# Hymba layer on eight cores: w_ada's products turned to row sums on VectorE

## What was changed

c is spread over the partitions as a row of 1024: two diagonals by VectorE, two matmuls with ones, two copies by ScalarE. The host lays three in four of w_ada's tiles with the output channel on the partitions and c's index along the row, and VectorE multiplies each by that row and sums along it in one instruction; the fourth kind, the scale of the odd channel tiles, stays as it was and is summed by TensorE in 8 matmuls per quarter. Shift and scale now come for one channel tile at a time. Squares of x get a room of their own each, and VectorE adds three pairs before TensorE sums them. The constants land ahead of x, and two weight pieces between the halves of w_ada's first quarter. Late in the kernel the second head's query split goes ahead of the mask and the memory's output, the second head's scores ahead of the next pair's keys, and the copies of the next pair's values go from steps 1 and 3 of a head to 5 and 7.

```diff
-    BY_VECTOR = KT - 2
+
+    BY_VECTOR = 3
...
+    later = buf["spare"][:, :, NB:]
+    c_row, c_diag = later[:, 2 * KT - 2:, :], later[:, KT:KT + 2, :]
+
+    def square_at(k):
+        return later[:, k, :]
+
+    def mods_after(k):
+
+        return k // 2 * 5 + (5 if k % 2 else 2)
...
-            sp.wait_ge(ada_done, b)
+            sp.wait_ge(mod_step, mods_after(2 * b - 1))
...
-        load_x(0)
-        load_x(1)
-        for name, dst in (("cols", cols), ("const", const), ("fcols", fcols), ("resets", resets), ("w_gates", wg_land)):
-            sp.dma_start(dst[tuple(slice(None) for _ in dst.shape)], a[name]).then_inc(par_landed, 16)
-        load_x(2)
-        load_x(3)
-        for quarter in range(QUARTERS):
-            load_ada(quarter)
+        for name, dst in (("const", const), ("cols", cols)):
+            sp.dma_start(dst[:, :], a[name]).then_inc(par_landed, 16)
+        for q in range(4):
+            load_x(q)
+        load_ada(0, 0)
+        load_w(0)
+        load_w(1)
+        for name, dst in (("w_gates", wg_land), ("fcols", fcols), ("resets", resets)):
+            sp.dma_start(dst[tuple(slice(None) for _ in dst.shape)], a[name]).then_inc(ada_landed[1], 16)
+        load_ada(0, 1)
+        for quarter in range(1, QUARTERS):
+            load_ada(quarter, 0)
+            load_ada(quarter, 1)
             load_w(2 * quarter)
             load_w(2 * quarter + 1)
-            if quarter == 1:
-                load_x(4)
         for b, qs in ((1, (5, 6)), (2, (7, 8)), (3, range(9, PIECES))):
             load_rows_of_x(b)
+            if b == 1:
+                load_x(4)
...
+        def spread_c():
+            pe.wait_ge(c_step, 2)
+            for half in range(2):
+                ins = pe.matmul(ps[:, half, :], ones, c_diag[:, half, :], start=True, stop=True)
+            ins.then_inc(c_step, 1)
+
         def first_sums():
-            for k in range(KT):
-                pe.wait_ge(squared, k + 1)
-                ins = pe.matmul(ps[:, BANK_SUMS, :], ones, sq[:, k % 2, :], start=(k == 0), stop=(k == KT - 1))
-                ins.then_inc(squares_read if k < KT - 1 else sums_done, 1)
+
+            for k in (0, 1, 2, 4, 6):
+                if k < 2:
+                    pe.wait_ge(squared, k + 1)
+                else:
+                    pe.wait_ge(pairs_added, k // 2)
+                ins = pe.matmul(ps[:, BANK_SUMS, :], ones, square_at(k), start=(k == 0), stop=(k == 6))
+            ins.then_inc(sums_done, 1)
...
-        def ada_tile(quarter, at, k):
-            return ada_land[:, quarter, k, at * P:(at + 1) * P]
-
-        def ada_rows(quarter):
-
-            pe.wait_ge(ada_landed[2 * quarter + 1], 16)
+        def ada_column(quarter):
+
+            if quarter:
+                pe.wait_ge(ada_landed[2 * quarter + 1], 16)
+            else:
+                pe.wait_ge(ada_landed[1], 4 * 16)
             if quarter >= 2:
-                pe.wait_ge(mod_step, 2 * (quarter - 1))
-            for at in range(4):
-                for k in range(BY_VECTOR, KT):
-                    pe.matmul(ps[:, ADA_BANK + quarter % 2, at:at + 1], ada_tile(quarter, at, k), cols[:, C_C + k:C_C + k + 1],
-                              start=(at == 0 and k == BY_VECTOR), stop=False)
-
-        def ada_columns(quarter):
-
-            pe.wait_ge(ada_added, BY_VECTOR * (quarter + 1))
-            for at in range(4):
-                ins = pe.matmul(ps[:, ADA_BANK + quarter % 2, at:at + 1], ada_tile(quarter, at, 0), ones[:, 0:1], start=False, stop=(at == 3))
+                pe.wait_ge(mod_step, mods_after(2 * quarter - 3))
+            for k in range(KT):
+                ins = pe.matmul(ps[:, ADA_BANK + quarter % 2, 0:1], ada_land[:, quarter, 6 + k // 4, k % 4 * P:(k % 4 + 1) * P],
+                                cols[:, C_C + k:C_C + k + 1], start=(k == 0), stop=(k == KT - 1))
             ins.then_inc(ada_done, 1)
...
-                if b == 0 and j + 1 < QUARTERS:
-                    ada_rows(j + 1)
-                    ada_columns(j + 1)
...
-                    if b == 0 and j == 3 and t == 1:
-                        spread_roots(1)
+                    if b == 0 and t == 1:
+                        if j + 1 < QUARTERS:
+                            ada_column(j + 1)
+                        else:
+                            spread_roots(1)
...
+        def copy_c():
+            act.wait_ge(c_step, 3)
+            for half in range(2):
+                act.activation(c_row[:, half, :], ps[:, half, :], ACT.Copy).then_inc(c_step, 1)
...
-            act.wait_ge(mod_step, 2 * (q % 4 + 1))
             for i in range(XK):
                 k = q % 4 * XK + i
+                if q < 4:
+                    act.wait_ge(mod_step, mods_after(k))
...
+        def diagonals_of_c():
+            for half in range(2):
+                first = C_C + 4 * half
+                dve.tensor_mul(c_diag[:, half, :].rearrange("p (k n) -> p k n", n=P), ident.unsqueeze(1).broadcast_to([P, 4, P]),
+                               cols[:, first:first + 4].unsqueeze(2).broadcast_to([P, 4, P])).then_inc(c_step, 1)
+
+        def add_pair(k):
+            dve.wait_ge(squared, k + 2)
+            dve.tensor_add(square_at(k), square_at(k), square_at(k + 1)).then_inc(pairs_added, 1)
...
-        def weigh_rows(quarter):
-
-            total = ada_land[:, quarter, 0, :]
-            for k in range(BY_VECTOR):
-                if k % 4 == 0:
-                    dve.wait_ge(ada_landed[2 * quarter + k // 4], 16)
-                c_col = cols[:, C_C + k:C_C + k + 1]
-                if k == 0:
-                    dve.tensor_scalar(total, total, c_col, None, ALU.mult).then_inc(ada_added, 1)
-                else:
-                    dve.wait_ge(ada_added, BY_VECTOR * quarter + k)
-                    dve.scalar_tensor_tensor(out=total, in0=ada_land[:, quarter, k, :], scalar=c_col, in1=total, op0=ALU.mult,
-                                             op1=ALU.add).then_inc(ada_added, 1)
-
...
+        def weigh(quarter, at):
+
+            if quarter or at < 2:
+                dve.wait_ge(ada_landed[2 * quarter + at // 2], 16)
+            else:
+                dve.wait_ge(ada_landed[1], 4 * 16)
+            tile = ada_land[:, quarter, 2 * at:2 * at + 2, :]
+            column = (shift, scale)[at % 2][:, 2 * quarter + at // 2:2 * quarter + at // 2 + 1]
+            dve.tensor_tensor_reduce(out=tile, in0=tile, in1=c_row[:, :, :], scale=1.0, scalar=0.0, op0=ALU.mult, op1=ALU.add,
+                                     accum_out=column).then_inc(ada_added, 1)
+
+        def modulation(k):
+
+            quarter = k // 2
+            dve.wait_ge(ada_added, BY_VECTOR * quarter + (3 if k % 2 else 2))
+            if k % 2 == 0:
+                both = mod[:, 0:2 * KT].rearrange("p (s j) -> p s j", s=2)[:, :, k:k + 1]
+                biases = cols[:, C_SHIFT:C_SHIFT + 2 * KT].rearrange("p (s j) -> p s j", s=2)[:, :, k:k + 1]
+                dve.tensor_add(both, both, biases).then_inc(mod_step, 1)
+            else:
+                dve.tensor_add(shift[:, k:k + 1], shift[:, k:k + 1], cols[:, C_SHIFT + k:C_SHIFT + k + 1]).then_inc(mod_step, 1)
+                dve.wait_ge(ada_done, quarter + 1)
+                dve.tensor_add(scale[:, k:k + 1], ps[:, ADA_BANK + quarter % 2, 0:1], cols[:, C_SHIFT + KT + k:C_SHIFT + KT + k + 1]
+                               ).then_inc(mod_step, 1)
+            dve.wait_ge(mod_step, mods_after(k) - 1)
+            dve.scalar_tensor_tensor(out=gain[:, k:k + 1], in0=scale[:, k:k + 1], scalar=1.0, in1=cols[:, C_NORM + k:C_NORM + k + 1],
                                      op0=ALU.add, op1=ALU.mult).then_inc(mod_step, 1)
...
-        split_gates()
-        weigh_rows(0)
+        dve.wait_ge(par_landed, 2 * 16)
+        diagonals_of_c()
+        add_pair(2)
+        add_pair(4)
+        dve.wait_ge(c_step, 5)
+        weigh(0, 0)
+        add_pair(6)
+        weigh(0, 1)
+        modulation(0)
+        weigh(0, 2)
         normalize(0)
-        modulation(0)
-        for quarter in range(1, QUARTERS):
-            weigh_rows(quarter)
-            split_h(quarter - 1)
-            write_low(dve, 2 * quarter - 2)
-            write_low(dve, 2 * quarter - 1)
-            normalize(quarter)
-            modulation(quarter)
-        logit_gains()
-        write_low(dve, KT - 2)
-        write_low(dve, KT - 1)
-        split_h(3)
+        modulation(1)
+        for quarter in range(QUARTERS):
+            if quarter + 1 < QUARTERS:
+                normalize(quarter + 1)
+            else:
+                logit_gains()
+            write_low(dve, 2 * quarter)
+            write_low(dve, 2 * quarter + 1)
+            split_h(quarter)
+            if quarter == 0:
+                split_gates()
+            if quarter + 1 < QUARTERS:
+                weigh(quarter + 1, 0)
+                weigh(quarter + 1, 1)
+                modulation(2 * quarter + 2)
+                weigh(quarter + 1, 2)
```

(97 more changed lines are left out.)

## The computation

```python
mod = c @ w_ada[l] + b_ada[l]
shift, scale, gate = jnp.split(mod, 3, axis=-1)
h = rms_norm(x, norm_g[l]) * (1.0 + scale[:, None, :]) + shift[:, None, :]
u = h @ w_in[l]
...
h_m = mlstm_chunkwise(mq, mk, mv, ig, lf)
h_m = jax.nn.sigmoid(m_o.astype(f32)).reshape(B, S, M_HEADS, M_DH) * h_m
y_m = head_layer_norm(h_m, mlstm_norm_g[l]).astype(x.dtype) * jax.nn.silu(m_z)
...
h_f = forgetting_attention(fq, fk, fv, logf)
y_f = h_f.reshape(B, S, F_W).astype(x.dtype) * jax.nn.silu(f_z)
y = jnp.concatenate([y_m, y_f], axis=-1) @ w_out[l]
x = x + gate[:, None, :] * y
```

## The kernel as it stood

| | |
|---|---|
| time, median of 3 | 679.94 us |
| profiled execution, its own time | 677.19 us |
| its span, on the slowest core | 675.0 us |
| busy: PE, DVE, ACT, POOL | 95%, 60%, 46%, 32% |
| chain that ended last: PE, DVE, DMA | 66%, 16%, 8% |
| GB/s in the first four slices of 16.9 us | 269, 339, 329, 315 |

### One profiled run, no edit

The page is one execution under the profiler, slowest core; times in us unless marked ns, Lnnn a source line. Parts: engine busy times, 40 slices in busy tenths (PEclk is TensorE's granted clock), DMA queues, the critical chain, the costliest instruction groups (busy, mean ns, idle before and its releaser), DMA issues.

```text
span 675.0 us, 9390 instructions; the slowest of 8 cores (666.7 to 675.0 us)
## 1 busy us (share of the span) xinstructions
PE 642.8 (95%) x3376; PEld 532.2 (79%) x3376; DVE 404.3 (60%) x774; ACT 310.2 (46%) x584; POOL 216.6 (32%) x223
## 2 busy tenths in 40 slices
PE   4799999999999997989999999999999879999997
PEld 1687677777887787978888877878889678899986
DVE  1783673644799994763241214494446768888744
ACT  3534951313422432552131324363336758787951
POOL 0000210123322134442131425466445552414650
PEclk9687999999999999999999998999999989999999
DMA  8999852553322134663142386675847547333341
GB/s 269 339 329 315 223 152 79 181 163 110 102 95 92 70 128 150 190 183 118 48 141 78 91 193 158 109 155 138 161 78 234 168 136 231 111 139 127 125 125 62
DMA packets 34593, 102.89 MB, mean 152 GB/s; under 512 B 4627, under 2 KB 6035, under 8 KB 31092
## 3 DMA queue, kind: packets, MB, share of 16 engines
q1 hardware_dynamic: 28756, 83.92, 44.0%
q0 software_dynamic: 5792, 18.39, 7.9%
HBM read 83.25 MB, written 19.04 MB: 152 GB/s over the span
## 4 chain that ended last, share of the span: by engine, by line
PE 66%; DVE 16%; DMA 8%; issue 4%; ACT 3%; POOL 2%; SPq 1%; DVEq 0%; ACTq 0%
PE ps L767 21%; PE ps L742 13%; PE ps L779 8%; PE ps L1952 4%; DVE conv L1394 4%; PE ps L1967 4%; PE ps L1931 4%; PE ps L2005 3%; DMA ada_land<-in_w_ada 3%; PE ps L722 2%; DVE ring L431 2%; DVE conv L1390 2%; PE ps L848 2%; DMA land<-in_w_tiles 2%; DMA memory<-scratch_v_m 2%
## 5 line engine op out<-in xcount | busy, mean ns | idle before, releaser
L779 PE MATMUL ps<-h_second,ring 128*128 128x256 f32 (+2 forms) x528 | 81.2, 312 | 2.3 <-POOL ring L431 1.5
L779 PEld LDWEIGHTS ps<-h_second,ring 128*128 128x128 f32 x528 | 72.7, 188 | 9.3 <-issue 1.8
L767 PE MATMUL ps<-ring,h_second 128*128 128x512 f32 x288 | 72.9, 403 | 0.0
L767 PE MATMUL ps<-ring,h_first 128*128 128x512 f32 x288 | 70.9, 397 | 1.8 <-POOL ring L431 1.0
L767 PEld LDWEIGHTS ps<-ring,h_first 128*128 128x128 f32 x288 | 53.8, 188 | 16.3 <-POOL ring L431 1.9
L767 PEld LDWEIGHTS ps<-ring,h_second 128*128 128x128 f32 x288 | 54.0, 191 | 12.0
L2066 DVE TENSOR_TENSOR probs<-ps,probs 128x512 fp32r<-128x512 f32 x64 | 44.1, 689 | 28.4 <-ACT probs L2172 27.7
L590 POOL DMA_DIRECT2D scratch_v_m<-stag x14 | 11.4, 814 | 136.2 <-ACT stag L1021 136.2
L742 PE MATMUL ps<-ring,h_first 128*128 128x512 f32 x192 | 53.8, 440 | 1.2 <-DVE h_first L1348 1.1
L1021 ACT ACTIVATE stag<-ps 128x512 f32<-128x512 f32 x30 | 17.8, 597 | 80.3 <-PE ps L767 50.8
L742 PEld LDWEIGHTS ps<-ring,h_first 128*128 128x128 f32 x192 | 40.5, 213 | 12.9 <-DVE h_first L1348 1.6
(11 more groups left out here) (264 smaller groups left out, 1327.5 us busy)
## 6 DMA issues: line engine op xcount, KB each, us to landing
land<-in_w_tiles SPq DMA_DIRECT2D x48, 256.0 KB, 3.6
xb<-in_xT SPq DMA_DIRECT2D x16, 512.0 KB, 7.5
ada_land<-in_w_ada SPq DMA_DIRECT2D x8, 1024.0 KB, 15.5
land<-in_w_groups SPq DMA_DIRECT2D x32, 256.0 KB, 3.9
pair<-scratch_g SPq DMA_DIRECT2D x8, 1024.0 KB, 6.4
x_rows<-in_x_rows SPq DMA_DIRECT2D x3, 2048.0 KB, 16.3
xb<-in_w_ada_gate SPq DMA_DIRECT2D x8, 512.0 KB, 5.6
scratch_k_f<-stag POOLq DMA_DIRECT2D x16, 256.0 KB, 3.3
```

Of the source, the lines that this page charges most:

```text
L767: ins = pe.matmul(bank, tokens(x, k, tok), piece[:, w, :], start=(k == 0 and x == 0 and w == 0), stop=(k == KT - 1 and x == 1))
L779: ins = pe.matmul(out, piece[:, w, k % 4 * P:(k % 4 + 1) * P], tokens(x, k, tok), start=(k == 0 and w == 0 and x == 0), stop=(k == KT - 1 ...
```

## A guess before measuring

The prediction took TensorE to carry most of the chain between opening and late part, with VectorE pacing the opening's steps: 679.9 - 6.5 (opening) - 3.5 (late) = 670 us, range 663 to 677.5.

## Measured

Run time went down by 0.74%.

The changed kernel takes 674.61 us (median of 6 runs, 673.81 to 675.95) where the kernel before takes 679.72 (679.15 to 684.22, 6 runs): ratio 0.9926, 95% interval 0.9899 to 0.9953. That is 5.1 us or 0.7%, inside the range, but half of what was forecast. The profiled execution took 675.34 us, its slowest core 673.5.

The account below looks back on a forecast made before the run.

Parts of the forecast that it names:

- the opening: First block: an earlier first step and shorter steps, less about 2 us given back, save some 6.5 us.
- the late changes: Late in the kernel: second head's query split moves ahead, ScalarE stops waiting for the next pair's values; 3.5 us saved.
- The first step's start: First block: TensorE's projection starts near 27 us instead of 30.77, 4 us earlier, needing only w_ada's first quarter.
- The landing: Second half of w_ada's first quarter lands near 19.3 us, 6.2 us (2.1 MB at 339 GB/s) before the second quarter's 25.45.
- the sum: The prediction's arithmetic over opening and late part: 679.9 - 6.5 - 3.5 = 670 us.
- What follows the landing: Before first projection: VectorE's row sum, two normalizes, subtraction at about 1.22 us each, two 0.68 us tails, small steps, ScalarE waits.
- The steps: First block, first to fourth step: three steps fall from 31.7 us to 27, 4.5 less.
- the pacer: First block's steps: VectorE sets the pace at 8.7 us per step; TensorE's own step is near 9.
- Given back at the next block: Next block's inverse roots on ScalarE come late and give back about 2 us of the opening's gain.
- The range: Whole kernel: time between 663 and 677.5 us, likeliest 670.
- The likeliest case: Whole kernel: faster by over 1%, chance 0.7; likeliest time 670 us.
- The slower case: Opening: row sum takes twice the multiply's 1.22 us, steps 12.3 us, nothing won late; about 685 us, slower chance 0.05.

## Looking back

### Why the prediction was half right

The main cause of the 5.1 us is the opening. With the late changes undone the kernel ran at 0.9936 of the time before (0.9909 to 0.9962), as good as the whole change at 0.9926; with the late changes alone it ran at 1.0005 (0.9980 to 1.0030). The forecast was 670 us, 9.9 us faster, 6.5 by the opening and 3.5 late. The opening's first block ends, for this account, where TensorE first spreads the next block's inverse roots. On each of three chips there is one trace with the old opening and one with the new (for the other two chips: the kernel before with the late changes added, and the changed kernel with them undone). The old opening gets there at 65.8, 66.9 and 65.4 us, the new one at 63.3, 61.9 and 62.4: 3.5 us on the mean of the cores. That gain reaches the end: on the chip where both were timed alone, the mean of the eight cores' spans (median over the runs) is 682.9 us before, 679.1 with the new opening and 683.3 with the late changes. On the latest core of each trace the same stage is at 70.2, 70.0 and 68.0 against 64.6, 64.1 and 64.5: 5.0 us. The metric is the slowest core, and 5.0 lies close to the 5.1 measured; but the latest core here need not be the last at the end (in the kernel before, core 6, at 70.2, ended at 674.8 us, and core 2, at 65.1, at 675.0), so this second agreement is not shown to be more than that.

**The first step's start** (forecast 27 us, 4 sooner). The cause was right: the step waits for the first quarter of w_ada, not the second. The landing was mis-sized. The second half of that quarter was put at 19.3 us, by bytes at a steady rate back from the second quarter's landing; it was 23.9 in the changed kernel (mean), 22.5 and 23.3 in the two other traces of this opening. In the kernel before this half did land at 19.3 us (19.4 to 19.5 in three more traces with its order of loads). So what failed is that the sum let it keep its place, while the change itself puts the loads in a new order. Part of the lateness is the two weight pieces that the change puts between the halves: with them behind, the half landed 2.2 us and projection started 1.9 us sooner. The Trainium skill's page "DMA: Bandwidth & Descriptors", in "Queues, rings and completion order", says that each DMA engine takes a ring's descriptors in order; the trace agrees, the half behind two pieces lands later by 2.2 us. The 1.7 us between that landing, 21.1, and the 19.4 of the old order on the same chip stay open: with the small loads put back between the pieces of x, and the weight pieces left in front, the half landed at 22.3 us against 22.5, so their place alone does not explain it.

What follows the landing took 7.6 us, and 7.7 in the sum, but by another chain, so this agreement was luck. The sum had VectorE's row sum, two normalizes and a subtraction there. On the slowest core TensorE first sums the columns, 3.58 us at a granted clock of 0.50, and 3.9 us of VectorE's work come behind it. On the mean the start gained 2.5 us (33.2, 33.4 and 33.2 against 31.5, 30.0 and 30.8).

**The steps** (forecast 31.7 us down to 27 for three, 4.5 saved; the two figures themselves make 4.7). They came out 1.9 us shorter (29.7, 30.6 and 29.3 us in the three traces of the old opening, 28.0, 28.0 and 27.8 of the new), and not by what the sum counted. The 31.7 was read from one core. The sum had TensorE keep a third of the column matmuls: it keeps eight of twelve a quarter, 1.69 us of 2.57. And between the first step's start and the fourth's their number did not fall at all: the kernel before sums the columns of two quarters ahead of its first step and of two in this stretch, the changed kernel of one ahead and of three in it: 48 records in both (two to a matmul), 5.5 and 5.3 us. What got shorter is the projection: its 72 matmuls there take 21.5, 22.0 and 21.1 us with the old opening and 19.5, 19.4 and 19.4 with the new, and the granted clock says why.

VectorE did not become the pacer either. The later steps take 8.7 and 8.4 us, where the sum had 8.7 for VectorE; but in the third and fourth window below TensorE is busy 8.44 of 8.50 and 7.91 of 8.00 us, and VectorE 7.55 and 6.73. The chain through VectorE leaves TensorE idle for at most 0.1 us in each of these steps, so TensorE's own work paces them, and the number was met by luck. The first step takes 11.0 us, for TensorE begins it at half clock. The changed kernel by windows, core 4 (columns: us, length, busy time of PE, PEld, DVE, ACT and POOL with instructions, granted TensorE clock, DMA share, GB/s):

```profile
26.00:33.00 7.00, 3.26 (x16) 3.17 (x15) 5.78 (x10) 3.04 (x4) 0.00 (x0) 0.50 0.99 357
33.00:43.50 10.50, 10.28 (x44) 8.05 (x44) 8.95 (x22) 5.35 (x8) 0.00 (x0) 0.81 0.92 309
43.50:52.00 8.50, 8.44 (x44) 6.71 (x44) 7.55 (x16) 4.08 (x6) 0.00 (x0) 1.00 0.95 246
52.00:60.00 8.00, 7.91 (x43) 6.53 (x43) 6.73 (x16) 4.13 (x7) 0.00 (x0) 1.00 0.95 241
```

and in the kernel before, core 2, behind the columns that stand ahead of its second step, and in the third step:

```profile
41.90:44.70 2.80, 2.80 (x8) 2.23 (x8) 2.14 (x5) 2.26 (x4) 0.00 (x0) 0.50 1.00 353
...
53.10:62.40 9.30, 9.30 (x30) 7.12 (x30) 3.52 (x7) 7.59 (x14) 0.00 (x0) 0.69 0.97 323
```

From the second step on the changed kernel runs at the full 2.4 GHz; the kernel before fell back to 1.2 GHz behind its columns. The prediction did not count this, and by these traces it is what the steps won. The turned sums take part in it: with the old sums and only the order changed, projection started at 27.8 us, but the three steps held 72 column records, 8.1 us of them, with the clock at 0.50 in places. They took 34.2 us, and the roots came at 66.0 us, against 66.9 with the old opening on that chip. The pairwise adding of the squares, also part of the new opening, was not tried by itself.

**Given back at the next block** (forecast 2 us): from the fourth step's start to the roots 2.9 us before and 3.8 after, 0.9 us. The cause was right: TensorE now waits 0.85 us for the roots on every core, and before it waited on one core alone, 0.15 us.

So the opening's terms are 2.5 + 1.9 - 0.9 = 3.5 us on the mean where 6.5 were forecast.

**The late changes** (forecast 3.5 us, measured none). The waits that the forecast named were real, 4.6 us of ScalarE for the next pair's values and 4.5 us of TensorE's weight loads for VectorE's probabilities, and the long one went away: TensorE's longest wait for VectorE's probabilities fell from 3.4 to 1.0 us. But the step from a wait removed to time saved failed. New waits stand in its place, one of 1.4 us and four of at most 1.0: TensorE's waits in that stretch sum to 6.5 us on the core read, where they were 5.2 on the core read before. The stretch from the last projection to the end grew from 150.0 to 151.3 us (mean). In the metric neither a gain nor a loss is seen: the late changes alone ran at 1.0005 of the time before (0.9980 to 1.0030).

**The range and the way slower.** The range held the time by its width, with the opening at about half of its forecast and the late gain missing. The likeliest case, faster by over 1%, did not come: the gain is 0.7%. The slower case, a row sum at twice a multiply's price, did not come either: 1.22 us and 0.08 for its result.

### What to carry to other kernels

When work is taken off the path at the start of a kernel, ask first which load the new first step waits for and what the change itself queues ahead of it, and look at all cores: here the landing waited for lay between 25.4 and 31.0 us over the cores before, and between 22.6 and 25.6 after, so the latest core gained more than the mean. Count the work that is left inside the stretch you price: the columns grew cheaper, but one more group of them moved into it, and the time there was won by TensorE's clock. A busy time read while the clock is low (7.68 us for a step's projection) is not what the same work costs at full clock (5.59 us later in the same block), and a sum read from one core's steps can be 2 us off. A long wait that is removed by reordering is worth what TensorE idles less to the end of the stage, new waits counted.

### What the runs showed of the hardware

- Behind twelve matmuls of one column each (24 records, 2.57 us), TensorE's granted clock was found at 0.50 although the engine was busy without a gap: in the kernel with only the order changed, core 5, the twelve projection matmuls behind them took 5.33 us, against 2.81 ahead of them. It was not so behind every such group: over the cores of the four traces with the old sums, the next twelve took from 3.03 to 5.5 us. With eight such matmuls a step (16 records, 1.69 us) the clock stayed at 1.00 from the second step on, and twelve matmuls behind them took 3.03 to 3.05 us there on every core of the five traces with the new opening. That the smaller number is the cause was not tried by itself. The Trainium skill's page "TensorE: Matmul & The Clock Gate", in "Part 1: The HAM clock gate", lets the clock follow how busy the engine has been; at the start the trace agrees (0.50 from 26 to 33 us, 3.26 of 7.00 us busy), behind the columns the busy record alone does not tell it (2.80 of 2.80 us at 0.50).
- VectorE's multiply with its sum along 1024 elements takes 1.22 us for 128 rows, no more than a plain multiply of that size in the kernel before (1.22 us), and 0.08 us to read the sum.
- Loads of the same order land on the eight cores up to 5.6 us apart (25.4 to 31.0 us for w_ada's second quarter in the kernel before).
